# Modulation weights spread over the projection, and a gated stage in three fp32r products, in a diffusion backbone layer

### What is the reference?

```python
# six modulation vectors; the first two (shift1, scale1) are needed at once,
# the rest only behind the token mixer
m = silu(cond) @ w_mod + b_mod                  # w_mod: 1024 x 6144
shift1, scale1, gate1, shift2, scale2, gate2 = split(m, 6)
h = rms_norm(x, g_pre1) * (1 + scale1) + shift1
z = h @ w_in                                    # k, v, r, lora, gate | u, v of head group A
rkv = grid_dwconv(z[..., OFF_K:OFF_WD], conv_rkv)          # 3x3 taps
# head group A: chunked gMLP, 8 groups of 64 channels, chunks of 128 positions
uh, v32 = gelu(u), gelu(v)
vn = (v32 - mean(v32)) * rsqrt(var(v32) + LN_EPS) * ln_g + ln_b
s = einsum("gpq,bcqgd->bcpgd", w_spatial, vn) + b_s
out_a = uh * s
# then: RWKV-7 scans, output projection, mixture of experts with gate1, shift2, scale2, gate2
```

### Which lines change?

Seven of the twelve 2 MB pieces of w_mod stay in the first stage, whose order of tokens, transposes and rows is changed. The other 10 MB are ten pieces of 1 MB, one inside each of the first ten tiles of the projection: eight matmuls (`piece`) and two that turn its row (`fold_row`). The first tile of the projection takes the activations in five parts of 256 tokens instead of three. hT is no longer put together again. In the gated stage the first quarter of weights is loaded during the stage ahead; each quarter is split into high and low parts, and three fp32r products take the place of each fp32 one. The normalisation goes by quarters, the position mixing stands between the quarters of products (`spatial`), ScalarE moves its result to SBUF with the bias, the products with u follow tile by tile on GpSimd and VectorE, and the result is stored in two halves.

```diff
-    NM = 6 * D // 512
-    wmod = a["w_mod"][0].rearrange("(p k) n -> p k n", k=KT)
+    NM = NEARLY
...
-            if n in (1, 2, 3):
-                tokens(*parts[n - 1], s_x[n - 1])
+            if n < 3:
+                tokens(*parts[n], s_x[n])
...
-        for n in range(NM):
+        modulation(0)
+        modulation(1)
+        turn_row(0)
+        pe.wait_ge(s_rows, 12 * 16)
+        for z, m in enumerate((80, 108, 40)):
+            last = pe.transpose(psV[:, z, 0:m], rows[0:m, z, :], ident[0:m, 0:m])
+        last.then_inc(s_vt, 1)
+        for t in range(0, 3):
+            turn(t)
+        modulation(2)
+        turn_row(1)
+        for t in range(3, 6):
+            turn(t)
+        modulation(3)
+        turn_row(2)
+        turn_row(3)
+        for t in range(6, TT):
+            turn(t)
+        for n in range(4, NM):
             modulation(n)
-            if n:
-                turn_row(n - 1)
-            if n >= 3:
-                turn(n - 3)
-            if n == 6:
-                pe.wait_ge(s_rows, 12 * 16)
-                for z, m in enumerate((80, 108, 40)):
-                    last = pe.transpose(psV[:, z, 0:m], rows[0:m, z, :], ident[0:m, 0:m])
-                last.then_inc(s_vt, 1)
-        turn_row(NM - 1)
-        turn(TT - 1)
...
+shared = ExitStack()
+hx = sb(shared, "hx", [P, KT // 2, NTOK], F32R)
...
+    heads = ((0, 256), (256, 256), (512, 256), (768, 256), (1024, 256))
...
+        def load_both(i, first):
+            load(i, first)
+            for b in range(2):
+                if not first:
+                    sp.wait_ge(s_pw, 2 * i + b - 1)
+                src = wmod[:, :, bass.ds((4 * NEARLY + 4 * i + 2 * b) * P, 256)]
+                sp.dma_start(wq[b][:, :, :], src).then_inc(s_wq[b], 16)
+        passes(sp, NPIECE // 2, load_both)
+        load(5, False)
+        load(6, False)
         sp.wait_ge(s_wl, NF - 2)
         sp.dma_start(wr[0][:, :, :], win[:, :, 14 * P:15 * P]).then_inc(s_wr[0], 16)
+        sp.wait_ge(s_pw, NPIECE)
+        sp.dma_start(wa0[:, :, :], win[:, :, OFF_U + AW:OFF_U + AW + 256]).then_inc(s_w0, 16)
+        sp.wait_ge(s_w0, 16)
...
-        gp.wait_ge(s_pz, NF)
-        gp.tensor_tensor(hT[:, KT - 2:, CTX:], hl[:, KT - 2:, CTX:].bitcast(F32), hx[:, H - 2:, CTX:].bitcast(F32), ALU.add)
...
+        def fold_row(f):
+            pe.wait_ge(s_mr, f + 1)
+            for q in range(2):
+                last = pe.matmul(psQ[:, bass.ds(2 * f + q, 1), :].rearrange("p a b -> p (a b)"),
+                                 mrow[:, q * P:(q + 1) * P], fold, start=True, stop=True)
+            last.then_inc(s_pq, 1)
+        def piece(i, b, first):
+            f = 2 * i + b
+            if not (first and b == 0):
+                fold_row(f - 1)
+            else:
+                pe.wait_ge(s_wz, 1)
+            pe.wait_ge(s_wq[b], 16 * (i + 1))
+            for k in range(KT):
+                q = 32 * (k % 4)
+                last = pe.matmul(psW[q:q + 2, :], cs[:, :, k], wq[b][:, k, :], start=(k < 4), stop=(k >= 4))
+            last.then_inc(s_pw, 1)
+        def tile(i, b, first, cols=parts, more=True):
             pe.wait_ge(s_wl, 2 * i + b + 1)
             if not first:
                 pe.wait_ge(s_zev, 2 * i + b - 1)
-            for q, (n0, n) in enumerate(cols):
+            early = first and b == 0
+            for q, (n0, n) in enumerate(heads if early else cols):
                 at = n0 % 512
-                if first and b == 0:
+                if more and n0 >= 512 and cols[0][0] < 512 + n0 - 512 and q == (2 if early else 1):
+                    piece(i, b, first)
+                if early:
                     pe.wait_ge(s_hlv, q + 1)
                     pe.wait_ge(s_hlg, q + 1)
+                    q = n0 // 512
...
+                if more:
+                    act.wait_ge(s_pw, f + 1)
+                    if not (first and b == 0):
+                        act.wait_ge(s_pq, f)
+                    act.activation(mrow[:, :], psW[:, :], ACT.Copy).then_inc(s_mr, 1)
...
-        dve.wait_ge(s_pz, NF)
-        dve.tensor_tensor(hT[:, 0:H, CTX:], hl[:, 0:H, CTX:].bitcast(F32), hv[:, :, CTX:].bitcast(F32), ALU.add)
-        dve.tensor_tensor(hT[:, H:KT - 2, CTX:], hl[:, H:KT - 2, CTX:].bitcast(F32), hx[:, 0:H - 2, CTX:].bitcast(F32), ALU.add)
+        dve.wait_ge(s_pq, NPIECE)
+        dve.tensor_tensor(mod[:, 4 * NEARLY:, 0], psQ[:, :, 0], vec1[:, 4 * NEARLY:48], ALU.add)
...
+    wal = [nc.alloc_sbuf_tensor_at(f"wal{i}", [P, KT, 256], F32R, offset=o) for i, o in enumerate((wa0_at, wa1_at))]
+    wah = [hl[:, :, 0:CTX],
+           nc.alloc_sbuf_tensor_at("wah1", [P, KT, 256], F32R, offset=lw_at)]
     vn = sb(c3, "vn", [P, TL, AW])
+    ug = [sb(c3, f"ug{i}", [P, 256]) for i in range(4)]
...
+        def low(n):
+            lo = H if n == 0 else 0
+            gp.wait_ge(s_hw, n + 1)
+            gp.tensor_tensor(wal[n % 2][:, lo:, :], wa[n % 2][:, lo:, :], wah[n % 2][:, lo:, :].bitcast(F32),
+                             ALU.subtract).then_inc(s_lw, 1)
+        low(0)
+        low(1)
+        low(2)
+        for t in range(TL):
+            m = 2 * TL + t
+            gp.wait_ge(s_oe, 4)
+            gp.wait_ge(s_gelu, m + 1)
+            gp.tensor_tensor(vn[:, t, 0:256], vn[:, t, 0:256], ug[m % 4][:, :], ALU.mult).then_inc(s_og, 1)
+            if t == 2:
+                low(3)
...
+        def spatial(half):
+            pe.wait_ge(s_vn, 2 * (half + 1))
+            for g in range(4 * half, 4 * half + 4):
+                if g >= 2:
+                    pe.wait_ge(s_oe, g - 1)
+                pe.matmul(psG[g % 2][:, :, :], ws[:, g, :], vn[:, :, g * HD:(g + 1) * HD],
+                          start=True, stop=True).then_inc(s_sp, 1)
         for n in range(4):
-            pe.wait_ge(s_wa[n % 2], 16 * (n // 2 + 1))
+            pe.wait_ge(s_lw, n + 1)
+            if n == 0:
+                pe.wait_ge(s_l0, 1)
             for t in range(TL):
                 m = n * TL + t
                 if m >= 4:
                     pe.wait_ge(s_gelu, m - 3)
+                cols = slice(CTX + t * P, CTX + (t + 1) * P)
                 for k in range(KT):
-                    last = pe.matmul(psA[m % 4][:, 0:256], hT[:, k, CTX + t * P:CTX + (t + 1) * P],
-                                     wa[n % 2][:, k, :], start=(k == 0), stop=(k == KT - 1))
+                    hi = hv[:, k, cols] if k < H else hx[:, k - H, cols]
+                    o = psA[m % 4][:, 0:256]
+                    pe.matmul(o, hi, wah[n % 2][:, k, :], start=(k == 0), stop=False)
+                    pe.matmul(o, hi, wal[n % 2][:, k, :], start=False, stop=False)
+                    last = pe.matmul(o, hl[:, k, cols], wah[n % 2][:, k, :], start=False, stop=(k == KT - 1))
                 last.then_inc(s_pa, 1)
-        pe.wait_ge(s_wse, 1)
-        pe.wait_ge(s_vn, 2)
-        for g in range(8):
-            if g >= 2:
-                pe.wait_ge(s_oa, g - 1)
-            pe.matmul(psG[g % 2][:, :, :], wsT[:, g, :], vn[:, :, g * HD:(g + 1) * HD],
-                      start=True, stop=True).then_inc(s_sp, 1)
+            if n == 0:
+                pe.wait_ge(s_ws, 16)
+                for g in range(8):
+                    last = pe.transpose(psT[:, g // 4, g % 4, :], ws[:, g, :], ident)
+                last.then_inc(s_wst, 1)
+            if n == 1:
+                pe.wait_ge(s_wse, 1)
+                spatial(0)
+            if n == 2:
+                spatial(1)
...
+        def high(n):
+            if n == 0:
+                act.activation(wah[0][:, :, :], wa[0][:, :, :], ACT.Copy).then_inc(s_hw, 1)
+                return
+            if n == 1:
+                act.wait_ge(s_st, 32)
+            else:
+                act.wait_ge(s_pa, TL * (n - 1))
+            act.wait_ge(s_wa[n % 2], 32 if n == 3 else 16)
+            act.activation(wah[n % 2][:, :, :], wa[n % 2][:, :, :], ACT.Copy).then_inc(s_hw, 1)
+        def root(q):
+            act.wait_ge(s_var, 2 * q + 2)
+            act.activation(st[:, 2, 2 * q:2 * q + 2, :], st[:, 1, 2 * q:2 * q + 2, :], ACT.Sqrt, scale=1.0 / HD,
+                           bias=eps[:, 1:2]).then_inc(s_std, 1)
+        def gated(half):
+            for g in range(4 * half, 4 * half + 4):
+                act.wait_ge(s_sp, g + 1)
+                act.activation(vn[:, :, g * HD:(g + 1) * HD], psG[g % 2][:, :, :], ACT.Identity,
+                               bias=vec3[:, 32 + g:33 + g]).then_inc(s_oe, 1)
+        high(0)
+        for n in range(4):
             for t in range(TL):
                 m = n * TL + t
                 act.wait_ge(s_pa, m + 1)
-                act.activation(dst[:, t, h * 256:(h + 1) * 256], psA[m % 4][:, 0:256],
-                               ACT.Gelu_apprx_tanh).then_inc(s_gelu, 1)
-            if n == 2:
-                for hf in range(2):
-                    act.wait_ge(s_var, hf + 1)
-                    act.activation(st[:, 2, hf, :], st[:, 1, hf, :], ACT.Sqrt, scale=1.0 / HD,
```

(200 more changed lines are left out.)

19 lines of the change are left out of this document (2 added, 17 removed).

### Where does the old version spend its time?

One profiled execution on the slowest core, in us unless ns is written; L12 is line 12 of the kernel. 1 busy time (PEld: TensorE's weight loads), 2 busy tenths in 40 slices (PEclk: granted clock), 3 DMA queues, 4 the chain that ended last, 5 costly groups with the idle time before them and its releaser, 6 DMA issues. The chain is left out here.

```text
span 1747.4 us, 24708 instructions
## 1 busy us (share of the span) xinstructions
PE 1467.8 (84%) x8729; PEld 1188.4 (68%) x8729; DVE 1074.2 (61%) x1495; ACT 717.6 (41%) x1238; POOL 570.3 (33%) x832
## 2 busy tenths in 40 slices
PE   4749999599794689999999999599954999999953
PEld 1338887588563678999999988345543787777741
DVE  1358888506255456666666655456636988887846
ACT  1241111111143355555455432222311888877733
POOL 0052122200005666666655620211101344444310
PEclk9779999799855799999999999699965999999986
DMA  9911110201323333233232220531132899999926
GB/s 364 352 37 49 36 36 25 72 25 52 106 121 76 76 70 71 61 82 73 70 75 67 68 57 16 201 134 61 55 148 110 299 384 363 371 355 346 349 84 273
DMA packets 205099, 247.61 MB, mean 142 GB/s; under 512 B 79060, under 2 KB 161848, under 8 KB 192184
## 3 DMA queue, kind: packets, MB, share of 16 engines
q1 hardware_dynamic: 193840, 224.48, 37.8%
q0 software_dynamic: 9664, 17.32, 2.7%
q10 hardware_dynamic: 1480, 4.31, 0.6%
HBM read 212.33 MB, written 51.55 MB: 151 GB/s over the span
## 5 line engine op out<-in xcount | busy, mean ns | idle before, releaser
L554 DVE SCALAR_TENSOR_TENSOR kvr<-zp,convw,kvr 128x1024 f32 (+1 forms) x96 | 140.5, 1464 | 12.7 <-DVE kvr L554 1.1
L472 PE MATMUL psZ<-hl,wh 128*128 128x512 f32 (+1 forms) x360 | 125.3, 348 | 0.0
L438 POOL TENSOR_TENSOR wl<-wr,wh 128x1024 fp32r<-128x1024 f32 x15 | 39.9, 2657 | 240.0 <-ACT wh L496 240.0
L1676 PE MATMUL ps6Y<-wo,oT 128*128 128x512 f32 x256 | 113.4, 601 | 3.3 <-issue 2.2
L627 PE MATMUL psA<-wa,hT 128*128 128x256 f32 x512 | 112.8, 384 | 2.9 <-DMA wa<-in_w_in 2.9
L627 PEld LDWEIGHTS psA<-wa,hT 128*128 128x128 f32 x512 | 98.7, 193 | 17.0 <-DMA wa<-in_w_in 3.3
L2158 PE MATMUL ps8G<-whi,hgTh 128*128 128x512 f32 x264 | 107.8, 408 | 0.9 <-DVE wgul L2264 0.9
L2160 PE MATMUL ps8G<-whi,hgTl 128*128 128x512 f32 x264 | 104.9, 397 | 0.0
L2159 PE MATMUL ps8G<-wgul,hgTh 128*128 128x512 f32 x264 | 104.9, 397 | 0.0
L2264 DVE TENSOR_TENSOR wgul<-wgu,whi 128x2048 fp32r<-128x2048 f32 x33 | 75.8, 2296 | 43.3 <-ACT whi L2211 43.3
L1251 DVE COPY_PREDICATED xl<-cst,ps5T 128x256 f32<-128x256 uint32 x120 | 52.8, 440 | 68.2 <-PE ps5T L1051 68.2
(11 more groups left out here) (359 smaller groups left out, 4048.2 us busy)
## 6 DMA issues: line engine op xcount, KB each, us to landing
wgu<-in_w_gate SPq DMA_DIRECT2D x33, 1024.0 KB, 7.4
wgu<-in_w_up SPq DMA_DIRECT2D x33, 1024.0 KB, 16.1
wd<-in_w_down SPq DMA_DIRECT2D x33, 1024.0 KB, 17.1
wm<-in_w_mod SPq DMA_DIRECT2D x12, 2048.0 KB, 15.2
scratch_low<-lTe SPq DMA_DIRECT2D x40, 256.0 KB, 2.3
lTa<-scratch_low SPq DMA_DIRECT2D x40, 256.0 KB, 2.9
yp<-scratch_ypair SPq DMA_DIRECT2D x16, 512.0 KB, 10.3
wr<-in_w_in SPq DMA_DIRECT2D x15, 512.0 KB, 4.0
```

The costliest lines, as they stand in the source:

```text
L472: pe.matmul(psZ[b][:, q, at:at + n], wh[b][:, k, :], lo, start=False, stop=False)
L554: ins = dve.scalar_tensor_tensor(out=og, in0=src, scalar=w, in1=og, op0=ALU.mult, op1=ALU.add)
L1676: last = pe.matmul(psY[:, n, :], oT[t % 2][:, k, :], wo[:, k, n * 512:(n + 1) * 512], start=(k == 0), stop=(k == KT - 1))
```

### What were the times without the change?

| | before |
|---|---|
| time, median of three | 1745.47 us |
| the profiled execution: its time, its span | 1749.22 us, 1747.4 us |
| TensorE, VectorE, ScalarE, GpSimd busy | 84%, 61%, 41%, 33% |
| first 98.4 us: TensorE busy, granted clock, data moved | 59.55 us, 0.88, 318 GB/s |
| 150 to 200 us: TensorE, VectorE busy | 50.00 us, 45.42 us |
| 316 to 330 us: TensorE, VectorE, GpSimd busy | 3.96 us, 11.90 us, 8.73 us |
| 400 to 450 us: TensorE, VectorE busy | 50.00 us, 31.82 us |

### What did the forecast say?

The prediction gave each of three stages in the first 470 us its own limit, the first bound by transfers. Its terms, 35 + 6 - 11 + 12 + 17 = 59 us off, gave 1687 us, range 1670 to 1706.

### Faster or slower?

The edit saved 3.0% of the run time.

The changed kernel takes 1695.47 us (median of four runs, 1692.26 to 1697.84) against 1745.09 us for the kernel before in the same comparison: 49.6 us less, a ratio of 0.970 with a 95% interval of 0.968 to 0.972.

What follows compares the result with a forecast made beforehand.

Steps and rivals of the forecast that it cites:

- The first stage: First stage, bound by transfers: ten megabytes less give 27 us, scaling of hT overlapping the last three pieces 8: 35 us off.
- The start of the projection: Second stage: TensorE, released by GpSimd's low part, starts some 6 us sooner with parts of 256 tokens.
- The pieces: Projection: ten pieces at 1.5 us each, 15 us in all, part hidden since VectorE's taps last nearly as long: 11 us added.
- The entry to the gated stage: From TensorE's last projection product: about 21 us becomes 9 without rebuilding hT and with weights already there, 12 us off.
- The gated stage: Third stage: fp32r products 20 us off, shorter tail, mixing moved inside with waits of 3 to 4 us each: net 17 off.
- the tail: End of the gated stage, from its last product to the next stage: 17 us shrinks to 7.
- The way to slower: Projection pieces stall ten tiles by 6 us each, VectorE's taps slip, gated stage loses 50 us: about 1765 us; chance slower 0.02.

### Why was the prediction right, and where it missed?

The prediction was 1687 us within 1670 to 1706; measured are 1695.47 us. The direction and the main terms hold; one term was mis-sized by 12 us. The total missed by less, since the other terms together brought 4 us more than was said; that they offset a part is luck.

**The main causes of the 49.6 us.** Two parts were each shown by undoing them. With all modulation weights back in the first stage the kernel took 1713.56 us: spreading 10 MB of them over the projection is worth 18.1 us. With the gated stage, its late first load and the rebuilding of hT as before it took 1715.04 us: those are worth 19.6 us. What remains, 49.6 - 18.1 - 19.6 = 11.9 us, belongs to the rest of the change, the new order of the first stage and the earlier start of the projection. This part is a difference of runs that supposes that the parts add up; it was not run alone. Its size is loose: the part of the kernel that no edit touches varies by 8 us between the traces, and the traces' first three stages alone, without it, give 16.0 us for the spreading, 18.8 for the gated stage and 16.1 for the remainder. So the remainder is worth 12 to 16 us, not far below the other two.

**The first stage: 35 us said, 37.7 measured.** The argument was that transfers bind it, so that ten megabytes less are 27 us, and that the scaling now overlaps the last pieces, 8 us. With all twelve pieces put back the stage ended at 90.86 us instead of 64.16 us, which is 26.7 us for the volume, and 101.82 us was the old end, which leaves 11.0 us for the order. The stage now stands near the point where its limit changes hands: the last three pieces follow each other at 3.7 us, each through product, copy by VectorE and turned row, with no wait for weights, while the data themselves end near 57 us, an estimate from 386 GB/s up to 45 us and 300 on average from 45 to 60 us, only some 2.5 us ahead of the last products at 59.30 us. What still fewer bytes would bring was not run.

**The start of the projection: 6 us said, 8.0 measured.** TensorE starts 6.4 us behind the first load instead of 14.4 us, now released by VectorE's low part of the weights. Half of it is given back: with no pieces in the projection TensorE's stretch there was still 207.8 us, 4.0 us more than the 203.7 us before. In that run TensorE waited 7.0 us for GpSimd's low weights, against 4.0 us in the kernel before, which is 3.0 of the 4.0 us.

**The pieces: 11 us said, 13.2 measured for the whole stretch, 9.2 of them the pieces'.** The prediction counted 1.5 us a piece, 15 us in all, of which some would hide. A piece with its row takes 1.40 us of TensorE from start to start, 14 us in all, near what was counted. The stretch grew by only 9.2 us (217.0 against 207.8), as TensorE's waits in it were 2.7 us with the pieces (1.3 of them for GpSimd's low weights) and 7.2 us without (7.0 of them for those weights). So a part did hide, but in the waits for GpSimd and not, as was said, behind VectorE's taps: these end at 276.1 us, 11 us ahead of TensorE.

**The entry to the gated stage: 12 us said, 13.5 measured.** From TensorE's last product to the first of the next stage it took 20.8 us and takes 7.3 us. Of these, 3.4 us are GpSimd's low part, for which TensorE waits.

**The gated stage: 17 us said, 5.0 measured. This is the step that failed.** It was counted as 20 us off for cheaper products and 10 us off for the tail, against 8 us for the mixing, now between the quarters, and 5 us of waits ahead of it. The tail came out: from the last product to the next stage it took 16.8 us and takes 6.4 us. The products nearly did: a tile takes 2.88 us instead of 3.45 us (ScalarE's gelus follow each other at these steps), 18 us for 32 tiles, and with the eight transposes now among them 17 us are left. Mis-sized was what the mixing costs inside: 9.5 us of waits and 13.1 us for the mixing products, 9.6 us more than the 13 counted. A part of that was in the sum itself, which spoke of 3 to 4 us of wait at each of two mixings and entered 5. The cause is one place in ScalarE's program: the root of the variances stood behind the sixth tile of the next quarter, 9 us after the variances were there at the first mixing and 16 us at the second. TensorE waited 4.45 and 5.02 us for the normalised v and then ran the four products of each mixing at a granted clock of 0.55 and 0.58, near the lower of its two levels, 1.2 GHz; ahead of the first wait, from 318 to 341.5 us, it had been 1.00. With the root two tiles earlier and nothing else changed the kernel took 1682.81 us, 12.7 us less: the waits were 1.8 us and the mixing products 7.8 us at full clock. The Trainium skill, "TensorE: Matmul & The Clock Gate", section "What's actually happening", says that the array is throttled by default and that activity releases it. By that rule a pause can bring the lower clock back, and the trace agrees: 0.55 behind a wait of 4.45 us, and 1.00 when the two waits had shrunk to 0.21 and 1.63 us.

**The way to slower.** It had each piece stalling its tile by 6 us at the lower clock. Stretches with pieces in them (125 to 140 and 200 to 213 us) ran at a clock of 1.00, and the only wait for the row from ScalarE was 1.4 us.

### What carries over to other kernels?

Where a stage is bound by loads and the next by TensorE, move the loads that are not needed yet: here 26.7 us came off for 9.2 us put on. When work is laced between products, place each small step of another engine at the moment its input is ready, not at a round place in that engine's loop: a root of 0.32 us that came 9 us late at one mixing and 16 us late at the other cost 12.7 us. And price a wait of TensorE at more than its length: the 7.7 us of waits that the earlier root took away brought 5.3 us more in the products behind them.

### What did the runs show of the hardware?

An fp32r matmul of 512 columns is followed by the next after 0.23 us (starts at 92.78, 93.01 and 93.24 us in the projection) and one of 256 columns after 0.12 us (287.03, 287.15, 287.27 us), at full clock and with new weights each time, though each weight load takes 0.19 us; a plain fp32 one of 256 columns takes 0.43 us in two records. Three fp32r products are therefore cheaper than one fp32 product, 2.88 against 3.45 us a tile. The tile reached this rate with each quarter's weights split into two parts beside the products. Further, each change of ScalarE's table cost 1.28 us and nothing visible beside it: the load at 339.11 us stood right behind an activation that ended at 339.09 us, and was followed by the root at 340.40 us. The Trainium skill, "ScalarE: Activation LUTs", section "What ACT_TABLE_LOAD costs", has the same 1283 ns for the load, and about 1380 ns more for a drain; the trace agrees on the first and shows none of the second here.
